# Two-layer hybrid encoder on eight cores: projections, both attentions and pooling in one woven stage

**Profiler page.** One profiled execution on the slowest core, in us unless ns is written; L12 is line 12 of the kernel. 1 busy time (PEld: TensorE's weight loads), 2 busy tenths in 40 slices (PEclk: granted clock), 3 DMA queues, 4 the chain that ended last, 5 costly groups with the idle time before them and its releaser, 6 DMA issues.

```text
span 5058.9 us, 78252 instructions; the slowest of 8 cores (5015.9 to 5058.9 us)
## 1 busy us (share of the span) xinstructions
PE 3947.7 (78%) x28118; PEld 1989.8 (39%) x28400; DVE 2086.2 (41%) x2870; ACT 1747.6 (35%) x2896; POOL 371.3 (7%) x404
## 2 busy tenths in 40 slices
PE   8586766626569999999985877665365899999999
PEld 2343332225434444444423433222354344444444
DVE  0232156556743333333102422666556433343442
ACT  0334377714322222222104344776243222222221
POOL 0000044400000000000000000444000000000000
PEclk8698855556679999999986998555576899999999
DMA  7499512032153333333265994120331533233322
GB/s 245 155 282 272 160 43 64 14 101 70 59 196 108 125 125 125 125 129 104 88 245 172 287 287 125 43 68 9 101 98 52 204 121 123 102 125 118 125 104 88
DMA packets 427093, 656.13 MB, mean 130 GB/s; under 512 B 251360, under 2 KB 308832, under 8 KB 414176
## 3 DMA queue, kind: packets, MB, share of 16 engines
q1 hardware_dynamic: 417216, 615.20, 37.9%
q10 hardware_dynamic: 9216, 33.56, 1.6%
q0 software_dynamic: 288, 2.36, 0.2%
HBM read 518.14 MB, written 135.27 MB: 129 GB/s over the span
## 4 chain that ended last, share of the span: by engine, by line
PE 61%; DVE 11%; ACT 8%; issue 8%; DMA 7%; POOL 3%; SPq 2%; DVEq 0%; ACTq 0%; another core or an unknown queue 0%; POOLq 0%
PE psall L799 23%; PE psall L813 12%; PE psall L590 4%; PE psall L773 4%; PE psall L546 3%; DVE accD L1251 3%; DVE rden L1322 2%; POOL accD L1476 2%; PE psall L653 2%; DMA wi_scr<-obuf 2%; PE psall L719 2%; PE psall L597 2%; POOL accO L1475 1%; PE psall L627 1%; ACT junk L859 1%
## 5 line engine op out<-in xcount | busy, mean ns | idle before, releaser
L799 PE MATMUL psall<-hT,wis 128*128 128x512 bf16 x5516 | 1246.8, 382 | 24.0 <-DVE actb L1392 14.4
L799 PEld LDWEIGHTS psall<-hT,wis 128*128 128x128 bf16 x5632 | 551.9, 98 | 685.8 <-issue 36.3
L813 PE MATMUL psall<-wosb,actb 128*128 128x512 bf16 x2752 | 638.1, 389 | 51.1 <-DVE actb L1392 47.5
L1392 DVE TENSOR_TENSOR actb<-psall,sil 128x512 bf16<-128x512 f32 x352 | 243.5, 692 | 849.4 <-ACT sil L1086 849.2
L1086 ACT ACTIVATE sil<-psall 128x512 f32<-128x512 f32 x352 | 210.1, 597 | 1002.3 <-PE psall L799 1001.9
L1245 DVE TENSOR_TENSOR PT<-sbias,BA 128x512 bf16<-128x512 bf16 (+1 forms) x576 | 336.6, 601 | 330.0 <-ACT sbias L966 314.9
L653 PE MATMUL psall<-PT,Vd 128*64 128x192 bf16 (+1 forms) x1800 | 274.6, 319 | 246.9 <-DVE PT L1245 225.0
L813 PEld LDWEIGHTS psall<-wosb,actb 128*128 128x128 bf16 x2816 | 277.7, 100 | 387.8 <-issue 85.7
L1032 ACT ACTIVATE sbc<-psall 128x512 bf16<-128x512 f32 x384 | 227.3, 596 | 366.3 <-PE psall L700 352.5
L590 PE MATMUL psall<-hT,winb 128*128 128x512 bf16 x1504 | 332.2, 379 | 20.6 <-ACT hT L908 18.2
L966 ACT ACTIVATE sbias<-psall 128x512 bf16<-128x512 f32 (+1 forms) x576 | 318.9, 582 | 74.1 <-PE psall L627 70.5
(11 more groups left out here) (115 smaller groups left out, 4512.5 us busy)
## 6 DMA issues: line engine op xcount, KB each, us to landing
wis<-wi_scr SPq DMA_DIRECT2D x176, 1024.0 KB, 4.9
stage<-w_ada SPq DMA_DIRECT2D x32, 1536.0 KB, 8.4
stage<-w_ffn_in SPq DMA_DIRECT2D x64, 704.0 KB, 8.1
xt<-x SPq DMA_DIRECT2D x16, 2048.0 KB, 11.5
xt<-xs SPq DMA_DIRECT2D x16, 2048.0 KB, 11.6
qk_scr<-qst SPq DMA_DIRECT2D x192, 128.0 KB, 5.6
stage<-w_ffn_out SPq DMA_DIRECT2D x44, 512.0 KB, 6.3
wi_scr<-obuf SPq DMA_DIRECT2D x64, 352.0 KB, 7.8
```

Source lines behind the costliest of these rows:

```text
L799: mm = e.matmul(pb[(j % 2) * 2 + gi], lhsT=wis[N % 3][:, j % 2, gi, k, :], rhs=hT3[:, k, :], start=(k == 0), stop=(k == 7))
L813: mm = e.matmul(pb[4 + g % 2], lhsT=actb[:, j, s * 128:(s + 1) * 128], rhs=wosb[:, j, nh * 512:(nh + 1) * 512], start=(j == 0), stop=(j == ...
```

**Old kernel.**

| | before |
|---|---|
| time, median of 3 runs | 5072.78 us (5059.36 to 5202.09) |
| the profiled execution, slowest core | span 5058.9 us (cores 5015.9 to 5058.9) |
| PE / PEld / DVE / ACT / POOL busy | 3947.7 / 1989.8 / 2086.2 / 1747.6 / 371.3 us |
| mean granted clock of that core | 0.815 |
| chain that ended last | PE 61%, DVE 11%, ACT 8%, issue 8%, DMA 7%, POOL 3% |
| DMA moved | 656.13 MB |

**Computes.**

```python
mod = c_act @ w_ada[l] + b_ada[l]                       # shift, scale, gate, twice
h = rmsnorm(x, norm_mix[l]) * (1.0 + sc1[:, None]) + sh1[:, None]
z = h @ w_in[l]                                         # 1024 -> 2560
qa, ka, va, ub, qc, kc, vc = jnp.split(z, splits, axis=-1)
oa = dilated_mixture_attention(qa, ka, va)   # |distance| <= 64 steps at dilations 1, 4, 16, ALiBi
oa = rmsnorm(from_heads(oa), norm_a_out[l])  # the three branches weighted by their softmax denominators
ob = multiscale_pool(ub, w_pool[l], pool_scale[l])      # windows 2, 4, 8, 16
oc = neighbourhood_attention(qc, kc, vc, rpb[l])        # 64 x 64 grid, 8 rows x 16 columns, bias
oc = rmsnorm(from_heads(oc), norm_c_out[l])
mix = jnp.concatenate([oa, ob, oc], axis=-1) @ w_out[l]
x = x + g1[:, None] * mix
h2 = rmsnorm(x, norm_ffn[l]) * (1.0 + sc2[:, None]) + sh2[:, None]
gate, up = jnp.split(h2 @ w_ffn_in[l], 2, axis=-1)      # 2 x 2816
x = x + g2[:, None] * ((jax.nn.silu(gate) * up) @ w_ffn_out[l])
```

**Patch.** Stages 1 to 4 of a layer become one. A first phase normalises x, transposes the rows into `hT`, which stays in SBUF for the whole layer, and projects the first pair of heads and the dilated attention's value rows. Then come 228 steps (132 of dilated, 96 of neighbourhood attention) in which scores of step s, projection units planned for step s, and values of step s-2 follow each other; the units compute the next pair's queries and keys (`QK`), the remaining value and pooling rows (`TC`), modulation (`AD`) and pooling (`PB`, `PW`). Queries and keys go from PSUM to SBUF and no longer through DRAM; dilated keys are read with a stride. Value rows in DRAM carry 64 ones beside the values, so that one matmul of 128 output rows gives values and denominators. The three branches accumulate in the same PSUM banks. The reciprocal is Exp(-Ln(x)) on ScalarE. Modulation is computed on VectorE from streamed weights. GpSimd's queue casts the FFN's first weights from DRAM to DRAM, and the FFN's second weights are loaded raw and multiplied by the gate in the first FFN tile. The FFN's matmuls are the same.

```diff
+def a_chunks(p, g):
+    out = []
+    bs = ((0,), (0, 1), (0, 1), (1,))[g]
+    out += [("D16", p, g, 0, b) for b in bs]
+    out += [("D1", p, g, c, 0) for c in range(4)]
+    out += [("D4", p, g, 0, 0), ("D4", p, g, 2, 0)]
+    ev0 = len(out) - 1
+    out += [("D4", p, g, 1, 0), ("D4", p, g, 3, 0)]
+    out += [("D16", p, g, 1, b) for b in bs]
+    return out, ev0, len(out) - 1
...
+def c_span(m):
+    if m == 0:
+        return 0, 8
+    if m == 1:
+        return 0, 12
+    return 4 * m - 3, min(64, 4 * m + 8)
...
+def chunk_list():
+    chunks, evs, pair_first = [], {}, []
+    for p in range(3):
+        pair_first.append(len(chunks))
+        for g in range(4):
+            ch, e0, e1 = a_chunks(p, g)
+            evs[len(chunks) + e0] = ("A", p, g, 0)
+            evs[len(chunks) + e1] = ("A", p, g, 1)
+            chunks += ch
+    for q in range(3):
+        pair_first.append(len(chunks))
+        for m in range(16):
+            for j in range(2):
+                chunks.append(("C", q, m, j, 0))
+            if m % 2 == 0 and m >= 2:
+                evs[len(chunks) - 1] = ("C", q, m // 2 - 1, (m // 2 - 1) % 2)
+        evs[len(chunks) - 1] = ("C", q, 7, 1)
+    pair_first.append(len(chunks))
+    return chunks, evs, pair_first
...
+LAG = 2
...
+def mixer_plan(l):
+
+    at = {}
+    put = lambda s, u: at.setdefault(s, []).append(u)
+    for p6 in range(1, 6):
+        a, b = PAIR_AT[p6 - 1], PAIR_AT[p6]
+        for i, s in enumerate(spread(16, a + 1, b - 3)):
+            put(s, ("QK", p6, i % 2, i // 2))
+    n = 0
+    for p6, cnt in ((0, 11), (1, 11), (2, 10)):
+        a = PAIR_AT[p6]
+        for s in spread(cnt, a + 3, a + 35):
+            put(s, ("TC", n))
+            n += 1
+    pool = [(cb, tt) for cb in range(2) for tt in range(8)]
+    where = spread(8, PAIR_AT[4] + 4, PAIR_AT[5] - 2) + spread(8, PAIR_AT[5] + 1, PAIR_AT[6] - 4)
+    for (cb, tt), s in zip(pool, where):
+        put(s, ("PB", cb, tt))
+        put(s + 2, ("PW", cb, tt))
+    bg = {}
+    order = []
+    pieces = [(0, 2), (0, 3), (0, 4), (0, 5), (1, 0), (1, 1)] if l == 0 else [(1, 2), (1, 3), (1, 4), (1, 5)]
+    slots = spread(8 * len(pieces), 1, PAIR_AT[2] + 30)
+    for i, (pl, pj) in enumerate(pieces):
+        for k in range(8):
+            s = slots[8 * i + k]
+            bg.setdefault(s, []).append(("ada", pl, pj, k))
+        put(slots[8 * i + 7] + 1, ("AD", pl, pj))
+    for q, (a, b) in enumerate(((PAIR_AT[2] + 30, PAIR_AT[3] - 2), (PAIR_AT[3] - 2, PAIR_AT[3] + 10), (PAIR_AT[4] + 3, PAIR_AT[4] + 26))):
+        for i, s in enumerate(spread(4, a, b)):
+            bg.setdefault(s, []).append(("ec", q, i // 2, i % 2))
...
-                    for hh in range(2):
-                        rhs = PT[T % 4][:, hh, c0 + qa - q0:c0 + qb - q0]
-                        e.matmul(bank[hh * 64:(hh + 1) * 64, qa - sg * 256:qb - sg * 256],
-                                 lhsT=Vd[bi][:, r * nkb + jb, hh * 64:(hh + 1) * 64], rhs=rhs, start=first, stop=False, skip_group_check=True)
-                        mm = e.matmul(bank[hh * 64:(hh + 1) * 64, 256 + qa - sg * 256:256 + qb - sg * 256],
-                                      lhsT=onesb[:, 0:64], rhs=rhs, start=False, stop=last, skip_group_check=True)
...
+                if kind == "D16":
+                    x = c
+                    first = open_acc(x, (p6, g))
+                    for rh in range(8):
+                        V = V16[p6 % 2]
+                        t = 16 * b + 2 * rh + x
+                        for h in range(2):
+                            mm = e.matmul(pb[4 + 2 * h + x][:, rh * 64:rh * 64 + 64], lhsT=V[:, t, 64 * h:64 * h + 128],
+                                          rhs=P[:, h, rh * 64:rh * 64 + 64], start=(first and rh == 0), stop=True, skip_group_check=True)
...
+            for s in range(NCH + LAG):
+                if s < NCH:
+                    scores(s)
+                for u in at.get(s, []):
+                    unit(u)
+                if s >= LAG:
+                    values(s - LAG)
+                    if s - LAG in EVS:
+                        ev_seen += 1
+                        last_ev[EVS[s - LAG][3]] = l * NEV + ev_seen
...
+                if N > 0:
+                    e.wait_ge(s_ex, 2 * N - 1)
+                K, Q = KT[p6 % 2], QT[p6 % 2]
+                out = [pb[(2 * N + h) % 3] for h in range(2)]
...
+                if u[0] == "QK":
+                    p6, which, tt = u[1:]
+                    sl = 2 * (p6 % 2) + which
+                    if tt == 0:
+                        e.wait_ge(s_wq[sl], 16 * (3 * l + p6 // 2 + 1))
+                    if p6 == 0:
+                        e.wait_ge(s_hT, l * 32 + 4 * tt + 4)
+                    for k in range(8):
+                        mm = e.matmul(bank, lhsT=wqk[sl][:, k, :], rhs=hT[:, k, tt * 512:(tt + 1) * 512], start=(k == 0), stop=(k == 7), skip_group_check=True)
+                elif u[0] in ("TA", "TC"):
+                    n = u[1]
+                    if n == 0:
+                        e.wait_ge(s_wT, 16 * (3 * l + (1 if u[0] == "TA" else 3)))
+                    for k in range(8):
+                        mm = e.matmul(bank, lhsT=hT[:, k, n * 128:(n + 1) * 128], rhs=wT[:, k, :], start=(k == 0), stop=(k == 7), skip_group_check=True)
...
-                e.activation(out=sbias[T % 4][:, :, c0:c0 + q1 - q0], in_=ps3[:, b0:b0 + 2, c0:c0 + q1 - q0], func=AF.Exp).then_inc(s_ex, 1)
-                    e.copy(out=dst[:, :].rearrange("p (r i) -> p r i", r=d)[:, :, c * w:(c + 1) * w],
-                           in_=src[:, c * 512:(c + 1) * 512].rearrange("p (i r) -> p r i", r=d)).then_inc(s_dei, 1)
+                    for h in range(2):
+                        e.activation(out=SX[N % 4][:, h, 0:WDT[s]], in_=pb[(2 * N + h) % 3][:, 0:WDT[s]], func=AF.Exp).then_inc(s_ex, 1)
...
+                    e.activation(out=lnd[x][0:64, :], in_=pb[4 + x][64:128, :], func=AF.Ln).then_inc(s_l1, 1)
+                    e.activation(out=lnd[x][64:128, :], in_=pb[6 + x][0:64, :], func=AF.Ln).then_inc(s_l1, 1)
+                    e.wait_ge(s_l1, 2 * no)
+                    e.activation(out=lnd[x][:, :], in_=lnd[x][:, :], func=AF.Exp, scale=-1.0).then_inc(s_ln, 1)
+            stage_end()
...
-                e.reciprocal(out=accD[:, t0:t0 + 512], in_=accD[:, t0:t0 + 512]).then_inc(s_rec, 1)
+                        t = BA[p % 2][:, :, (0 if kind == "D1" else 1), :].unsqueeze(2).broadcast_to([128, 2, 2, 256])
+                        v = P[:, :, :].rearrange("p h (r i) -> p h r i", r=2)
+                        e.tensor_tensor(out=v, in0=v, in1=t, op=ALU.mult).then_inc(s_pt, 1)
...
+                e.scalar_tensor_tensor(out=x[:, :], in0=x[:, :], scalar=rs[:, s:s + 1], in1=A1b[:, :], op0=ALU.mult, op1=ALU.mult).then_inc(s_hf, 1)
+                e.wait_ge(s_hf, N + 1)
+                if n >= 4:
+                    e.wait_ge(s_tr, N - 3)
+                e.tensor_tensor(out=hrow[n % 4][:, :], in0=x[:, :], in1=sh1b[:, :], op=ALU.add).then_inc(s_h, 1)
...
+                    for h in range(2):
+                        hs = slice(64 * h, 64 * h + 64)
+                        if ev[0] == "A":
+                            dst = M[hs, :].rearrange("p (i rh x) -> p x rh i", i=64, rh=8)[:, x]
+                            i0 = pb[4 + 2 * h + x][hs, :].rearrange("p (rh i) -> p rh i", rh=8)
+                            i1 = lnd[x][hs, :].rearrange("p (rh i) -> p rh i", rh=8)
+                        else:
+                            dst = M[hs, x * 512:(x + 1) * 512]
+                            i0, i1 = pb[4 + 2 * h + x][hs, :], lnd[x][hs, :]
+                        op = e.tensor_tensor(out=dst, in0=i0, in1=i1, op=ALU.mult)
...
-                    e.tensor_tensor(out=accO[:, ts], in0=estg[n_add % 2][:, 0:256], in1=accO[:, ts], op=ALU.add)
-                    e.tensor_tensor(out=accD[:, ts], in0=estg[n_add % 2][:, 256:512], in1=accD[:, ts], op=ALU.add).then_inc(s_add, 1)
+            def cast_wi(i):
+                k, g, hf = i // 4, (i // 2) % 2, i % 2
+                c0 = g * DFF + hf * 1408
+                dst = wi_scr[l].rearrange("j p (g k c) -> p g k j c", g=2, k=8)[:, g, k, hf * 11:(hf + 1) * 11, :]
+                e.dma_start(out=dst, in_=w_fi[l, k * 128:(k + 1) * 128, c0:c0 + 1408].rearrange("p (j c) -> p j c", c=128)).then_inc(s_wic, 16)
...
+            def load_wfo(j):
+                J = l * 22 + j
+                if j >= 3:
+                    e.wait_ge(s_wop, J - 2)
+                e.dma_start(out=xp[:, J % 3, :], in_=w_fo[l, j * 128:(j + 1) * 128, :]).then_inc(s_wst[J % 3], 16)
...
+                e.tensor_tensor(out=wosb[:, j, :], in0=xp[:, J % 3, :], in1=xp[:, 3, :], op=ALU.mult).then_inc(s_wop, 1)
```

More of the change, by code:

```diff
@@ L55, in band_tasks @@
[L55 to L78, removed]
+    p = np.arange(128)[:, None]
@@ new lines, in host_constants, with grid_rows @@
+    return ba, em, band, pc
+def grid_rows():
+    a = np.arange(128) // 32
+    c = np.arange(128) % 32
```

(182 more changed lines are left out.)

1622 lines of the change are left out of this document (747 added, 875 removed).

**After the run.** Change in run time: -14.9%.

The woven kernel is faster, by less than forecast. It took 4303.7 and 4313.2 us (before: 5059.4, 5065.0 and 5072.8); the ratio is 0.8508, 95% interval 0.8487 to 0.8528. Its median over all four runs, 4396.3 us, counts two that were disturbed by a lower clock on a die; such runs are left out in all that follows. 4303.7 lies outside the range of 3560 to 4020.

The account below looks back on a forecast made before the run. Three engines near 410 us, incompletely overlapped, bound each woven stage at 570 us. First phases, woven stages and FFNs sum: 180 + 570 + 135 + 570 + 2 x 1142 = 3739; forecast 3760 us, range 3560 to 4020.

Parts of the forecast that it names:

- 410 us of VectorE and 390 of ScalarE: Woven stage: VectorE 145 weightings, 75 shorter ones, 190 normalising, evictions, modulation; ScalarE 260 exps, 85 denominators, 45 evictions and tables.
- it gave 450: Woven stage, TensorE: units 200, scores and values 175, pooling 30, so 405 us at full clock, perhaps 450 as granted.
- 175 us at the rate of long projection matmuls: Woven stage, TensorE: scores and values, about 1800 columns a step at the projection units' rate, 175 us.
- twice 554 ns: Woven stage, VectorE: 132 weightings at twice the 554 ns row from the profile before, 145 us.
- I take 570: Woven stage of 228 steps: three engines near 410 us won't overlap fully, so 570 us per layer.
- the lag of two steps, three score banks and one unit bank: Woven stage: these tie three engines near 410 us, which therefore won't overlap fully; 570 us taken.
- ScalarE's load (85 us): Woven stage, ScalarE: 48 denominator groups of three passes, 85 us of its 390.
- 180 and 135: Ahead of the woven stage: norm, transposes, first pair, value rows, 135 us with V's reload; layer 0 adds 45, 180.
- 45 us for the weights at bandwidth alone: Ahead of layer 0's woven stage: a third of the modulation weights, 45 us.
- 1142 each: FFN of each layer: stays at 1122 us, plus 20 for the first tile's raw output weights.
- the 20 us given to them: First FFN tile: now loads and scales raw output weights, 20 us more per layer.
- The way to slower: Woven stage: serial steps over 6 us, or GpSimd's queued casts hold its end; 6.2 us steps give 5430; slower 0.02.

**Why the prediction was right in direction and wrong in size.**

The main cause of the outcome: the kernel became about 757 us faster because all that stands ahead of the FFN shrank from 1410 to 1080 us in layer 0, and from 1398 (203 + 415 + 450 + 330) to 962 in layer 1. The FFN kept its time. Three parts were put back alone. With the next pair's query and key projections in one burst instead of spread over the attention steps, the kernel took 155 us more (one run); with denominators in matmuls of their own, 14 to 44 more; with all modulation weights read up front, instead of behind the attention, 255 more (4564 against 4309). The last number is an upper bound: up front the new kernel read them at 112 GB/s, where the old one had read them at about 230, and at the old pace some 190 of the 255 would not be there (an estimate). The rest of the 757, at least 300 us, belongs to the work that vanished (regrouping copies, GpSimd's sums, reciprocals, weight casts, queries and keys through DRAM) and to the other projections woven in; no run separates these.

**The loads of two engines were forecast well, TensorE's too low.** The forecast gave the woven stage 410 us of VectorE and 390 of ScalarE; the trace has 423 and 385. For TensorE it gave 450 and the trace has 526, at a granted clock of 0.80; scores and values, which were given 175 us at the rate of long projection matmuls, have rows that sum to 312. Two errors inside VectorE's sum hid each other: the weighting of a pair of heads was taken as twice 554 ns and took 690, and the normalising multiply of the dilated attention, which had no price of its own in the sum, took 2322 ns.

**The step that failed is "I take 570"**, the length of the woven stage in which these loads were to overlap. It was 833 and 796 us, 489 more in both layers, nearly all of a miss of 549 (4309 against 3760). TensorE idled for 307 us of the 833. The forecast saw that the engines wouldn't overlap fully, and put it down to the lag of two steps, three score banks and one unit bank; the 570 themselves came from no row. As to the lag that was wrong: with a lag of three steps the time was unchanged (ratio to before 0.852 against 0.851). TensorE's own work was not it either: with seven eighths of the woven projection matmuls left out the kernel was only 130 us faster. The banks were not tried. In layer 0's woven stage TensorE stood some 95 us for the one unit bank to be emptied and 58 us for ScalarE to empty the score banks, in part because VectorE and ScalarE were themselves held up by what follows. Three things that the forecast didn't price account for about 343 of the 549, if they may be added:

- 174 us: each of the 48 accumulator evictions a layer runs Ln, Ln and Exp on ScalarE (1.9 us), then two multiplies. VectorE's queue is in order, so it stood 74 us a layer before these multiplies, with weightings behind them, and in the neighbourhood part TensorE then waited for the bank, 3.5 us in the eviction looked at. The forecast counted these passes as ScalarE's load (85 us) and not as a chain. With the chain left out, and the values evicted without their denominators, the kernel fell from about 4182 to 4007 us; both of these had the writes of the next point in order.
- 127 us: scattered 2-byte writes, 96 multiplies at 2.32 us instead of 0.69 and 48 query evictions at 2.43 instead of 0.60. With both written in order (the outputs then come in another order) the kernel took 4171 to 4188 us.
- 42 us: the first modulation load of each woven stage stood behind 24.7 us of issues for the value rows, and VectorE stood 34 to 36 us for it, with TensorE behind it for 21.6 in layer 0. Issued first, the kernel took 4262 to 4270 us.

What is left of the 489 us, some 146, no run assigns. The first candidate is the unit bank: with ordered writes and without the chain TensorE still stood some 60 us for it in layer 0. No run gave the units a second bank, so this stays open.

The Trainium skill says in Perfetto Trace Analysis, Identifying the Most-Contended Engine, that the engine with the highest occupancy is to be optimised first, where TensorE is judged by its share of peak arithmetic and by the busy share of its weight loads. By busy shares, layer 0's woven stage has VectorE ahead (51%, against 46% of ScalarE and 32% of weight loads). The runs agree in part: ordered writes took 71 us off VectorE's 287 in the dilated part (and 28 off ScalarE) and gave 127 us over both layers, but leaving out the eviction chain took nothing off VectorE's work and gave 174.

**The first phases** took 247 and 166 us where 180 and 135 were forecast, 98 more. In layer 0 the first row is normalised at 96 us: the chain runs through the modulation weights until 62 us and then through two small transfers that turn the sums into rows, 24 and 9 us, where the forecast had 45 us for the weights at bandwidth alone. For layer 1's 31 us no cause is shown. **The FFN** took 1123 and 1137 us against 1142 each; the extra loads and scalings of the first tile cost less than the 20 us given to them.

**The way to slower**, steps run as a serial chain of 6 us or GpSimd's casts holding the stage, did not come: a step took 3.7 us on average (833 over 228). Serial behaviour was there, at the evictions.

**What to carry to other kernels.**

Sums of busy time bound a woven stage from below; here they were right within 4% for two engines and 14% too low for the third, and the stage took 1.6 times the busiest one. Ahead of such a forecast list the operations for which an in-order queue must stand (a reciprocal made on another engine, a load queued behind others) and charge each as wait times count. Price every instruction by its access pattern too, since the scattered one cost 3.4 times the ordered one of the same shape.

**What the runs showed of the hardware.**

- A VectorE multiply of 64x512 elements from PSUM to bf16 takes 688 ns with ordered writes and 2322 with single elements written 32 bytes apart; ScalarE's eviction of 128x512 takes 598 ns ordered and 2419 when consecutive elements go 1024 bytes apart. The Trainium skill has the rule in Advanced Engine Details and Errata, SBUF Cachelines: lines of 16 bytes, and a penalty where consecutive accesses are on different lines. The traces agree, with a factor of 3.4 and 4.0.
- The granted clock averaged 0.80 in the woven stage, a mixture of 2.4 and 1.2 GHz. With seven eighths of the projection matmuls left out it averaged 0.58 in the dilated part, so mostly 1.2 GHz, and with ordered writes and no eviction chain 0.85. In the first phase it was 0.99 with TensorE busy for 116 of 247 us. A part of what leaving TensorE work out gives was so taken back: in layer 0 the rows of the score and value matmuls, the same in both kernels, sum to 375 us with the projection matmuls left out and to 312 with them.
- Splitting each value matmul of 128 output rows into two of 64 on the same data, 3312 instead of 1656 in a layer, raised their summed busy time from 191 to 200 us: the two halves cost far less than twice the one.
- The modulation weights came in pieces of 1.5 MB, four in flight, at about 230 GB/s (25.2 MB in some 110 us) in the kernel before. In pieces of 512 KB, with three staging buffers and a store of 4 KB after every eighth piece, they came at 112 GB/s when all were read up front, though the DMA engines showed a busy share of 0.86 in the first 400 us. Each of those small stores took about 24 us to land. No run separates the size of the pieces, the number of buffers and the small stores.
